# Attention's first projection of a tile, whole ahead of the scores or split around the transposes

**Trace summary.** How to read it: one execution, slowest core, us unless ns; L and a number is a source line. 1 busy time by engine, 2 the same in 40 slices (tenths; PEclk the granted TensorE clock), 3 DMA queues, 4 the chain that set the end, 5 groups by cost and what they waited for, 6 DMA issues and landing times.

```text
span 2209.2 us, 34227 instructions
## 1 busy us (share of the span) xinstructions
PE 2201.9 (100%) x13110; PEld 2088.3 (95%) x13110; DVE 1089.5 (49%) x2076; ACT 704.5 (32%) x1654; POOL 666.3 (30%) x368
## 2 busy tenths in 40 slices
PE   9999999999999999999999999999999999999999
PEld 9999777789898898998999999999999999999999
DVE  6212444555646456364155568676666663313432
ACT  5201333335555555555221131101111113434311
POOL 5422220230310401303152353233332226576420
PEclk9999999999999999999999999999999999999999
DMA  8622222230220301304652322222122226656311
GB/s 266 205 83 73 72 81 82 73 107 25 64 83 30 115 29 31 114 27 159 228 181 62 107 80 68 68 68 77 60 75 67 72 73 201 182 167 202 94 49 50
DMA packets 312670, 218.19 MB, mean 99 GB/s; under 512 B 16332, under 2 KB 303679, under 8 KB 312544
## 3 DMA queue, kind: packets, MB, share of 16 engines
q1 hardware_dynamic: 219802, 117.33, 18.4%
q10 hardware_dynamic: 92742, 99.15, 13.4%
HBM read 160.15 MB, written 56.29 MB: 98 GB/s over the span
## 4 chain that ended last, share of the span: by engine, by line
PE 99%; DVE 0%; DMA 0%; issue 0%; ACT 0%; ACTq 0%; DVEq 0%
PE ps L639 28%; PE ps L641 28%; PE ps L640 28%; PE ps L931 3%; PE ps L904 3%; PE ps L779 1%; PE ps L780 1%; PE ps L922 1%; PE ps L850 1%; PE ps L855 1%; PE ps L1066 1%; PE ps L852 1%; PE ps L907 0%; PE ps L868 0%; PE ps L1082 0%; PE ps L834 0%
## 5 line engine op out<-in xcount | busy, mean ns | idle before, releaser
L639 PE MATMUL ps<-a_hi,w_hi 128*128 128x352 f32 x2920 | 946.8, 324 | 0.0
L641 PE MATMUL ps<-a_hi,w_lo 128*128 128x352 f32 x2920 | 936.9, 321 | 0.0
L640 PE MATMUL ps<-a_lo,w_hi 128*128 128x352 f32 x2920 | 936.3, 321 | 0.0
L537 POOL TENSOR_SCALAR w_hi<-w_raw 128x1024 fp32r<-128x1024 f32 x150 | 162.9, 1086 | 1404.4 <-PE ps L641 659.9
L639 PEld LDWEIGHTS ps<-a_hi,w_hi 128*128 128x128 f32 x2920 | 547.8, 188 | 3.4 <-issue 2.7
L640 PEld LDWEIGHTS ps<-a_lo,w_hi 128*128 128x128 f32 x2920 | 548.9, 188 | 0.4
L641 PEld LDWEIGHTS ps<-a_hi,w_lo 128*128 128x128 f32 x2920 | 548.4, 188 | 0.0
L539 POOL TENSOR_TENSOR w_lo<-w_raw,w_hi 128x1024 fp32r<-128x1024 f32 x150 | 363.8, 2425 | 12.5
L639 PE MATMUL ps<-w_hi,a_hi 128*128 128x384 f32 (+1 forms) x768 | 283.3, 369 | 0.0
L641 PE MATMUL ps<-w_hi,a_lo 128*128 128x384 f32 (+1 forms) x768 | 273.3, 356 | 0.0
L640 PE MATMUL ps<-w_lo,a_hi 128*128 128x384 f32 (+1 forms) x768 | 273.0, 355 | 0.0
(11 more groups left out here) (230 smaller groups left out, 2522.5 us busy)
## 6 DMA issues: line engine op xcount, KB each, us to landing
w_raw<-w_in SPq DMA_DIRECT2D x64, 512.0 KB, 4.3
w_raw<-w_down SPq DMA_DIRECT2D x48, 512.0 KB, 3.7
w_raw<-w_up SPq DMA_DIRECT2D x44, 512.0 KB, 3.8
hid_d<-scr ACTq DMA_DIRECT2D x22, 512.0 KB, 2.6
w_raw<-w_down SPq DMA_DIRECT2D x24, 384.0 KB, 3.3
scr<-gates_d ACTq DMA_DIRECT2D x24, 352.0 KB, 6.2
gates_d<-full ACTq DMA_DIRECT2D x13, 528.0 KB, 2.6
xt_d<-full ACTq DMA_DIRECT2D x1, 4224.0 KB
```

What stands on the lines that cost most here:

```text
L537: pool.tensor_scalar(hi, raw, 1.0, 0.0, ALU.mult, ALU.add).then_inc(S["w_hi_done"], 1)
L639: pe.matmul(out, lhs[0], rhs[0], start=start, stop=False)
L640: pe.matmul(out, lhs[0], rhs[1], start=False, stop=False)
L641: return pe.matmul(out, lhs[1], rhs[0], start=False, stop=stop)
```

**Timings so far.**

- time, median of 3 runs: 2211.22 us (2210.39 to 2211.68)
- span of the profiled execution: 2209.2 us
- TensorE matmul busy: 2201.9 us (100%)
- VectorE busy: 1089.5 us (49%)
- ScalarE busy: 704.5 us (32%)
- GpSimd busy: 666.3 us (30%)
- chain that ended last: PE 99%
- granted TensorE clock: 9 tenths or more in all 40 slices

**Task.**

```python
h = rms_norm(x, g_mix)
z = h @ w_in                       # holds dq, dk (two maps of 128 per head) and dv (256 per head)
dq = rope(rms_norm(dq, g_qn), pos)
dk = rope(rms_norm(dk, g_kn), pos)
...
s = einsum('bqhmd,bkhmd->bhmqk', q, k) * DA_DK ** -0.5
s = where(mask, s, min)            # block-causal, chunks of 64
p = softmax(s, axis=-1)
a = p[:, :, 0] - lam * p[:, :, 1]  # difference of the two maps
o_d = einsum('bhqk,bkhe->bqhe', a, v)
```

**Change tried.** Projection A of a tile has run its first three parts ahead of the scores and its last five behind the transposes of the probabilities. Now all eight parts run ahead of the scores, and the product with the values follows the transposes directly (in steps with a fill piece nothing changes). The first tile's projection, in the last step of retention, is no longer split either.

```diff
@@ -61,7 +61,6 @@
-EARLY = 3
@@ -858,7 +857,7 @@
                 if n == RET_TILES - 1:
                     pe.wait_ge(S["w_split"], U_DIFF + 3)
                     pe.wait_ge(S["gate_ev"], GATE_PIECES - 1)
-                    project(0, 0, PA_SLOT, PA_SLOT + 3, k1=EARLY)
+                    project(0, 0, PA_SLOT, PA_SLOT + 3).then_inc(S["pa_done"], 1)
@@ -987,7 +986,7 @@
                     if i >= 2:
                         pe.wait_ge(S["d_rope"], 2 * (n - 1))
                         pe.wait_ge(S["d_v"], n - 1)
-                    project(2 * (i % 2), i, PA_SLOT, PA_SLOT + 3, k1=EARLY)
+                    project(2 * (i % 2), i, PA_SLOT, PA_SLOT + 3).then_inc(S["pa_done"], 1)
@@ -1007,9 +1006,6 @@
                     transpose_a(i, 0, min(4, every)).then_inc(S["at0_tr"], 1)
-                if now:
-                    h, i, n = now
-                    project(2 * (i % 2), i, PA_SLOT, PA_SLOT + 3, k0=EARLY).then_inc(S["pa_done"], 1)
                 if fill:
                     h, k = fill
```

**Outcome.** The kernel now needs 1.4% more time.

| | before | after |
|---|---|---|
| time, median (lowest to highest) | 2210.8 us (2209.97 to 2211.68) | 2241.24 us (2240.84 to 2241.25) |
| ratio, 95% interval | | 1.0136 (1.0123 to 1.015) |
| span of the profiled execution | 2209.2 us | 2239.1 us |
| TensorE matmul busy | 2201.9 us | 2208.9 us |

The change makes the kernel 30.4 us slower.

The account below looks back on a forecast made before the run. TensorE, busy 2201.9 of 2209.2 us, was taken to bound the kernel. Waits of 28.2 us, +2.4 for weight loads and -2.4 for saved gaps gave 2211.2 + 28 = 2239 us, range 2229 to 2249.

Parts of the forecast that it names:

- TensorE as the bound: Whole kernel: TensorE is busy 2201.9 of 2209.2 us, so reordering its instructions matters only through idle time made or removed.
- The price of one step: Attention, before the product with the values: TensorE waits for VectorE's copy, 0.8 to 1.55 us a step, 28.2 us in all.
- The way to no loss that was named: Attention: copy early enough or later stages with hidden slack, only the saved gap counts, 2209 us; within 0.2% chance 0.04.
- The two small terms: Attention: unhidden first weight loads, +2.4 us, and one saved change between small matmuls and projection, -2.4 us.
- The first weight load behind each wait: Product with the values, after its wait: load no longer hidden, an estimated 0.1 us in 24 steps, +2.4 us.
- One change of shape less: Attention: one change fewer between small matmuls and projection saves about 0.09 us of gap in 28 steps, -2.4 us.
- fifteen matmuls: Behind the transposes of the probabilities: TensorE runs fifteen projection matmuls before the products, from 823.68 to 826.38, as cover.
- Sum: Whole kernel: 2211.2 + 28 = 2239 us, range 2229 to 2249; chance of slower 0.93.
- The second map's scores and the exponential of the first: Long attention tiles: those scores wait for that exponential, which should end while the products run; no cost given.

**Why the prediction was right.**

The main cause of the measured outcome, 2210.8 to 2241.24 us, is that TensorE stands idle between the transposes of the probabilities and the product with the values, 0.85 to 1.58 us in each of 24 steps, 29.5 us in all. VectorE's copy of the transposes, queued behind the row maximum of the scores, no longer runs under projection matmuls.

- **TensorE as the bound, so only its idle time counts.** This held. Before the change it waited nowhere in attention; after it, the product's wait for the copy is listed with 23.5 us in 24 times, and nothing else grew. What follows attention takes the same busy time as before, 1155 us of TensorE in 1160, at the same granted clock of 1.00, so nothing was given back or added there. The Trainium skill ("PSUM — Partial Sum Buffer", Engine vs sequencer instructions) says that matmuls start and complete in program order and that VectorE's queue is strict first in, first out. The trace agrees: while the product with 640 keys waited for 1.07 us, no later scores or projection matmul went ahead of it. The copy started 0.94 us after the transposes with the 640-key maximum ahead of it in the program, and 0.64 us after them with the copy put first.
- **The price of one step.** It was taken from the old trace as the copy's end minus the end of the transposes' issue, since that end depends on the scores and transposes and not on the projection between. Only two steps were worked out in the prediction, but the old trace gives 0.78, 0.94, 1.10, 1.26, 1.40 and 1.53 us for the six. It held: predicted for 256 to 896 keys were 0.8, 0.94, 1.1, 1.26, 1.4 and 1.55 us, 28.2 in four heads; measured are 0.85, 1.00, 1.17, 1.32, 1.45 and 1.58, 29.5. Each forecast was 0.03 to 0.07 us short, for want of the time from the copy's end to the product's issue (0.06 us in the step with 640 keys). The way to no loss that was named, a copy that comes early enough or slack in later stages, did not occur: the copy came late in each of the 24 steps, and the later stages gave nothing back.
- **The two small terms.** The first weight load behind each wait, no longer hidden, was to cost 0.1 us, +2.4, an estimate for which no row was given. It held: the product takes 0.10 or 0.11 us longer in each of the six steps, 0.6 in a head, and in the step with 640 keys its first weight load starts 0.01 us ahead of its first matmul and no longer 0.17. One change of shape less was to give 2.4 back (28 times 0.09 is 2.5). That shows only in the sum: one head takes 150.65 instead of 143.20 us from its first transposes to the next head's, 7.45 more, where the gaps alone are 7.37. So the two terms cancel within 0.1 us in a head, as predicted. A slip: "fifteen matmuls" is wrong in the last of the six steps, whose tile needs two passes and not three, ten matmuls; no term hung on it.
- **Sum.** 2239 us were predicted and 2241.24 measured. Of the 2.2 us between them, 1.3 are the undersized gaps and 0.3 the rest of the four heads; the last 0.6 were not traced, and the runs of the kernel before differ by more (2209.97 to 2211.68 us).
- **Late scores are not the cause.** The rival theory was that the whole projection ahead of the scores delays them, the exponentials and the weights, and that this delay costs the time. With the scores left at their old place and only the five parts put behind the product, the kernel took 2240.06 us, with 23.6 us of the same wait (23.5 in the changed kernel). With the scores as late as in the change and five parts of the other projection as cover, it took 2214.14 us. The 3 us left are four waits, 0.73 us each, for another copy, which those parts had covered.
- **The copy's end sets the loss.** With one part (three matmuls, two in the last tile) left as cover the kernel took 2229.25 us, and the product issued 1.67 us after the transposes' start in the step with 640 keys, where it is 1.68 with none. With the copy ahead of the row maximum, 7.7 us came back (2233.53 us) and the waits fell to 15.6 us. So about a quarter of the loss is the maximum's turn on VectorE, and the rest the copy itself, with what is handed over on both sides of it.
- **The second map's scores and the exponential of the first.** The second map's scores need that exponential, and the prediction said that it would end while the products run. It did: TensorE has no such wait in the changed kernel. Even with VectorE's copy put ahead of the maximum, less than 0.1 us was lost to it in the step with 896 keys.

**What to carry to other kernels.**

Where one engine is always busy, the work between a producer's and a consumer's instruction on it is cover for another engine's round trip; price its removal from the old trace, as the end of what the consumer needs minus the time at which it could issue, step by step, and multiply by the steps where both occur. Add the hand-over from the copy's end to the consumer's issue, 0.05 to 0.07 us a step here. Ask too what the moved work covered at the place it is taken from: five parts of another projection filled this gap and opened one of 0.73 us elsewhere. The cover need only be as long as the round trip (here up to 1.6 us, against the 2.7 us of five parts, or 1.8 in the step with 896 keys), and what waits first in the other engine's queue belongs to it.

**What the runs showed of the hardware.**

The busy share of matmuls hid a quarter of the loss. It rose from 2201.9 to 2208.9 us for the same 13110 instructions, and in a step the row shows 1.07 us idle where the distance between issues shows a gap of 1.32. The weight loads' waits, 29.0 us for the product, are close to the 30 measured. The Trainium skill ("Perfetto Trace Analysis", Identifying the Most-Contended Engine) warns that the busy share of matmuls is a poor measure of how close a kernel is to the roofline, because pipelined instructions look smaller in the trace, and names the busy share of weight loads as one of two that serve. The trace agrees, but the difference is small: the first falls by 1.0 point of the span (2201.9 of 2209.2 us to 2208.9 of 2239.1), the second by 1.2 (2088.3 to 2089.5 us), where the 29.9 us lost are 1.3%.
